# Sums of squares as two rounded products with ones in place of one full fp32 product

### Which function is being tuned?

```
def rms_norm_2(x, g):            # the same in rms_norm
    y = x * rsqrt(mean(x * x) + EPS)
    return y * g
...
q1 = rms_norm_2(q[..., 0, :], q_norm_g[i]);  k1 = rms_norm_2(k[..., 0, :], k_norm_g[i])
q2 = rms_norm_2(q[..., 1, :], q_norm_g[i]);  k2 = rms_norm_2(k[..., 1, :], k_norm_g[i])
o = diff_attention(q1, q2, k1, k2, v, lam)
```

### What does the change do?

Of the 37 sums of squares over a tile of 512 columns that `square_sum` makes, 24 are made in another way: the first norm, the feed-forward norm, and in each layer its first norm, all eight sums of queries and keys, the MLP's norm and the embedding gate's norm. VectorE rounds the squares to fp32r and subtracts (`sum_parts`), and TensorE runs two fp32r products with rounded ones, one on each part (`parts_sum`). The parts lie in tiles 8, 9 and 10 of `y_hi` and `y_lo`, which are free then. The other sums (four heads of retention, four of attention in each layer, the late final norm) stay as they were; the late norm gets a copy of one column to raise the semaphore. The sum at the start of the feed-forward part and of each MLP moves from behind the first unit to behind the second.

```
+        ones_r, ones2_r = sb("ones_r", [P, P], F32R), sb("ones2_r", [P, P], F32R)
+        norm_parts = [y_hi[:, 10, :], y_lo[:, 10, :]]
+        qk_parts = [[y_hi[:, 8 + i, :], y_lo[:, 8 + i, :]] for i in range(2)]
...
+            def parts_sum(dst=b_r1, w=ones_r, parts=norm_parts):
+                pe.wait_ge(squares_ready, sums.due())
+                pe.matmul(dst[:, :], w[:, :], parts[0], start=True, stop=False)
+                pe.matmul(dst[:, :], w[:, :], parts[1], start=False, stop=True)\
+                    .then_inc(square_sum_done, sump.up())
...
+            def sum_parts(src, parts):
+                V.wait_ge(vector_step, steps.now())
+                V.tensor_copy(parts[0], src).then_inc(vector_step, steps.up())
+                V.wait_ge(vector_step, steps.now())
+                V.tensor_tensor(parts[1], src, parts[0], ALU.subtract).then_inc(squares_ready, sums.up())
+                V.wait_ge(squares_ready, sums.now())
...
-                    if j == 0 and normed:
-                        square_sum()
+                    if j == 1 and normed:
+                        parts_sum()
...
                 def qk_in(j):
                     x, sq = value[j % 2], square[j % 2]
                     scaled(x, bank4(j), ul + L_QK, j)
-                    V.tensor_tensor(sq, x, x, ALU.mult).then_inc(squares_ready, sums.up())
-                    V.wait_ge(squares_ready, sums.now())
+                    V.tensor_tensor(sq, x, x, ALU.mult).then_inc(vector_step, steps.up())
+                    sum_parts(sq, qk_parts[j % 2])
```

More of the change, by code:

```diff
@@ L758, in next_y, with square_sum @@
                 pe.wait_ge(y_tile_ready, y_rdy.due())
-            def square_sum(dst=None, w=None, src=None):
+            def square_sum(dst, src):
                 pe.wait_ge(squares_ready, sums.due())
-                pe.matmul((b_r1 if dst is None else dst)[:, :], ones if w is None else w,
-                                  ssum[:, :] if src is None else src, start=True, stop=True)\
-                                      .then_inc(square_sum_done, sump.up())
+                pe.matmul(dst[:, :], ones, src, start=True, stop=True).then_inc(square_sum_done, sump.up())
+            def parts_sum(dst=b_r1, w=ones_r, parts=norm_parts):
[3 more added lines that the diff above has]
+                    .then_inc(square_sum_done, sump.up())
             def transposes(dst, src, n=QT):
@@ L812, in _ @@
             for j in range(4):
-                first_unit(j, next_a if j == 0 else None, square_sum if j == 2 else None)
+                first_unit(j, next_a if j == 0 else None, parts_sum if j == 2 else None)
             def hidden_unit(kv, q):
@@ L981, in _ @@
                     if j == 7:
-                        square_sum()
+                        square_sum(b_r1, ssum[:, :])
                     pe.wait_ge(probs_copied, ptr.due())
@@ L1050, in _ @@
                     unit(ul, j, 4, [bank4(j)], a_op(), 8,
-                         lambda k: square_sum() if (j, k) == (2, 2) else None)
+                         lambda k: parts_sum() if (j, k) == (2, 2) else None)
                 def attention_scores(s):
@@ L1089, in _ @@
                     unit(ul + L_QK, j, 4, [bank4(j)], a_op(), 8,
-                         lambda k, j=j: square_sum((b_r0, b_r1)[(j - 1) % 2], ones2, (tile_b, tile_c)[(j - 1) % 2])
+                         lambda k, j=j: parts_sum((b_r0, b_r1)[(j - 1) % 2], ones2_r, qk_parts[(j - 1) % 2])
                          if k == 3 and j > 0 else None)
@@ L1108, in mixed @@
                     if slot == 0:
-                        square_sum(b_r1, ones2, tile_c)
+                        parts_sum(b_r1, ones2_r, qk_parts[1])
                     elif slot % QT == 0:
-                        square_sum(b_r0)
+                        square_sum(b_r0, ssum[:, :])
                     if 2 <= slot <= 5:
@@ L1220, in square_tile @@
                 if k:
-                    ins = V.tensor_tensor(ssum[:, :], ssum[:, :], tmp, ALU.add)
+                    V.tensor_tensor(ssum[:, :], ssum[:, :], tmp, ALU.add).then_inc(vector_step, steps.up())
+                    V.wait_ge(vector_step, steps.now())
                     if last:
-                        ins.then_inc(squares_ready, sums.up())
-                        V.wait_ge(squares_ready, sums.now())
-                    else:
-                        ins.then_inc(vector_step, steps.up())
-                        V.wait_ge(vector_step, steps.now())
+                        sum_parts(ssum[:, :], norm_parts)
             def rms():
@@ L1272, in _ @@
                     ins.then_inc(vector_step, steps.up())
-            ins.then_inc(squares_ready, sums.up())
-            V.wait_ge(squares_ready, sums.now())
+            ins.then_inc(vector_step, steps.up())
+            V.wait_ge(ones_landed, 16)
+            V.tensor_copy(ones_r[:, :], ones).then_inc(vector_step, steps.up())
+            sum_parts(ssum[:, :], norm_parts)
             V.wait_ge(a_tile_ready, a_rdy.now())
@@ L1279, in _ @@
             V.wait_ge(constants_landed, 32)
+            V.tensor_copy(ones2_r[:, :], ones2).then_inc(vector_step, steps.up())
             V.wait_ge(parameters_landed, 16)
@@ L1907, in late_norm @@
                     if n < KD:
-                        square_tile(n, n == KD - 1)
+                        square_tile(n, False)
+                        if n == KD - 1:
+                            V.wait_ge(vector_step, steps.now())
+                            V.tensor_copy(ssum[:, 0:1], ssum[:, 0:1]).then_inc(squares_ready, sums.up())
+                            V.wait_ge(squares_ready, sums.now())
                     elif n == 15:
```

### Where does the old version spend its time?

One profiled execution on the slowest core, in us unless ns is written; L12 is line 12 of the kernel. 1 busy time (PEld: TensorE's weight loads), 2 busy tenths in 40 slices (PEclk: granted clock), 3 DMA queues, 4 the chain that ended last, 5 costly groups with the idle time before them and its releaser, 6 DMA issues.

```text
span 2661.5 us, 33228 instructions
## 1 busy us (share of the span) xinstructions
PE 2600.3 (98%) x11819; PEld 2083.7 (78%) x11819; DVE 1562.3 (59%) x2190; ACT 822.4 (31%) x1232; POOL 1521.0 (57%) x1820
## 2 busy tenths in 40 slices
PE   7999999999999999999999999999999999999999
PEld 6777777888888876678888888877667888888887
DVE  6666774388474769852575432657984237543265
ACT  5444444233222334433222111234443222211122
POOL 6634345567666753455566655764345556665576
PEclk9999999999999999999999999999999999999999
DMA  5311112222322231122223222232112222322223
GB/s 187 125 48 55 58 63 99 102 86 95 111 95 95 98 112 51 64 98 98 98 79 111 95 95 95 95 111 101 48 64 92 104 97 79 111 95 95 95 95 127
DMA packets 36832, 247.47 MB, mean 93 GB/s; under 512 B 4464, under 2 KB 4848, under 8 KB 7792
## 3 DMA queue, kind: packets, MB, share of 16 engines
q1 hardware_dynamic: 34704, 238.57, 25.3%
q10 hardware_dynamic: 2016, 7.35, 0.8%
HBM read 243.81 MB, written 2.10 MB: 92 GB/s over the span
## 4 chain that ended last, share of the span: by engine, by line
PE 79%; DVE 14%; ACT 2%; issue 1%; DVEq 0%; ACTq 0%
PE bank L728 13%; PE bank L730 13%; PE bank L729 13%; PE both L728 12%; PE both L730 12%; PE both L729 12%; DVE small L1371 1%; ACT prob L505 1%; PE bank L763 1%; DVE ssum L1761 1%; DVE prob L1783 1%; PE both L913 1%; DVE both L1364 1%; PE bank L899 1%; DVE prob L1780 1%
## 5 line engine op out<-in xcount | busy, mean ns | idle before, releaser
L333 POOL TENSOR_TENSOR w_lo<-raw,w_hi 128x256 fp32r<-128x256 f32 x1784 | 1498.7, 872 | 1050.0 <-ACT w_hi L390 1049.5
L390 ACT ACTIVATE w_hi<-raw 128x1024 fp32r<-128x1024 f32 x446 | 468.9, 1056 | 991.2 <-PE both L730 474.1
L728 PE MATMUL bank<-a_hi,w_hi 128*128 128x512 f32 x1352 | 553.6, 409 | 1.6 <-POOL w_lo L333 1.6
L730 PE MATMUL bank<-a_hi,w_lo 128*128 128x512 f32 x1352 | 529.1, 391 | 0.0
L729 PE MATMUL bank<-a_lo,w_hi 128*128 128x512 f32 x1352 | 528.8, 391 | 0.0
L728 PE MATMUL both<-a_hi,w_hi 128*128 128x512 f32 x848 | 335.2, 395 | 3.3 <-POOL w_lo L333 2.5
L730 PE MATMUL both<-a_hi,w_lo 128*128 128x512 f32 x848 | 330.2, 389 | 0.0
L729 PE MATMUL both<-a_lo,w_hi 128*128 128x512 f32 x848 | 330.0, 389 | 0.0
L728 PEld LDWEIGHTS bank<-a_hi,w_hi 128*128 128x128 f32 x1352 | 255.3, 189 | 63.5 <-issue 11.5
L729 PEld LDWEIGHTS bank<-a_lo,w_hi 128*128 128x128 f32 x1352 | 255.4, 189 | 56.1 <-issue 6.9
L730 PEld LDWEIGHTS bank<-a_hi,w_lo 128*128 128x128 f32 x1352 | 254.9, 189 | 55.1
(11 more groups left out here) (297 smaller groups left out, 3050.9 us busy)
## 6 DMA issues: line engine op xcount, KB each, us to landing
raw<-stream SPq DMA_DIRECT2D x223, 1024.0 KB, 4.8
h<-xT SPq DMA_DIRECT2D x8, 256.0 KB, 6.1
h<-xT ACTq DMA_DIRECT2D x1, 2048.0 KB, 7.5
outT<-h SPq DMA_DIRECT2D x8, 256.0 KB, 2.5
h<-decay ACTq DMA_DIRECT2D x1, 1024.0 KB, 4.9
h<-rope ACTq DMA_DIRECT2D x1, 1024.0 KB, 9.0
prob<-pT ACTq DMA_DIRECT2D x2, 512.0 KB, 3.3
par<-par ACTq DMA_DIRECT2D x2, 408.0 KB, 3.1
```

What stands on the lines that cost most here:

```text
L333: pool.tensor_tensor(w_lo[:, s, part], raw[:, s, part], w_hi[:, s, part], ALU.subtract).then_inc(lo_done, 1)
L390: act.activation(w_hi[:, s, cols], raw[:, s, cols], ACT.Copy).then_inc(hi_done, 1)
L728: pe.matmul(dst, w_hi[:, s, cols], rhs_hi(k), start=start and k == 0, stop=False)
L730: ins = pe.matmul(dst, w_lo[:, s, cols], rhs_hi(k), start=False, stop=stop and k == nk - 1)
```

### What were the times without the change?

| | us |
|---|---|
| median of 3 runs | 2661.84 (2660.43 to 2662.08) |
| the profiled execution | 2663.28 |
| its span in the profile | 2661.5 |

### What was predicted before the run?

TensorE, 98% busy, bounds most of the span, VectorE the query, key and mix chain. 22.6 + 3.3 + 1.2 - 0.4 + 1.2 + 0 + 1.7 = +29.6 on 2661.84 gives 2691 us, range 2672 to 2702.

### Faster or slower?

The kernel now needs 1.4% more time.

The changed kernel takes 2697.91 us (median of four runs, 2694.82 to 2701.73), the kernel before 2661.14 beside it. The ratio is 1.014, with a 95% interval of 1.0127 to 1.0152: slower, inside the range, 7 us above the predicted 2691. The profiled execution took 2694.82 with a span of 2692.9, 31.4 more than the span of before.

A forecast was written before the change was run, and what follows sets the result against it.

The forecast's parts named there:

- Which engine pays: Query and key units: VectorE's copy and subtraction, 2.0 us a sum, lengthen them; +11.3 a layer, +22.6 for both.
- both new operations fall wholly under GpSimd's work: Key units: copy and subtraction run beside GpSimd, so they take 2.0 us together, not 1.2.
- The working's 16.2: Queries and keys, per layer: time added by eight sums, written as 8 x 2.0, before what idle time absorbs.
- The saving: TensorE, each of 24 sums: two fp32r products cost 0.46 against 0.85 for fp32; 0.4 us saved, at most 9.6.
- sums of two products 0.23 apart: Sign expected in the new profile: each sum's two fp32r products start at the dense rate, 0.23 us apart.
- The mix stage: After each layer's keys: VectorE carries the chain, nothing takes the delay back. Rival that it does: 2665 to 2670, chance 0.06.
- one of the prediction's signs of being wrong: The prediction called itself wrong if a mix stage ends less late than it began.
- The embedding gate: Two sums: TensorE's third unit waits for VectorE's bank copies, some 2.9 idle; +1.6 us a layer, +3.3 in all.
- The second layer's norm and the first's: First norm of each layer: +1.2 us in the second, on VectorE's chain; -0.4 in the first, behind TensorE's work.
- The sums one unit later: Feed-forward start: TensorE waits 1.6 at the fourth unit, +1.2 us net; the two MLP starts taken as 0.
- The clock: TensorE: waits longer than 1.79 may bring half clock, 0 to 13.6 us; one place taken, +1.7.
- the eight places that the prediction named: Waits longer than 1.79: both gates, and in each layer the unit with the value copies and the last two sums.

The follow-up runs named there:

- the kernel with the late wait: Changed kernel with each query or key sum behind the seventh of eight steps of the next unit instead of the fourth: 2690.43 us, ratio 1.0108.
- queries and keys alone: Kernel before, with only the 16 sums of queries and keys in two parts: 2687.97 us, ratio 1.01.

### Why was the prediction right, and by how much it was off?

**Which engine pays.** Right. The queries and keys were put at +11.3 a layer; the traces show +11.9 and +12.9 up to the first mix steps. Each of these holds a stretch at clock 0.50, from 1011.8 in the first layer and from 1868.6 in the second, over which the same matmuls fall 1.6 further behind; less that, they are 10.3 and 11.3. The steps came mostly as written: results 7.75 apart (7.7 forecast) but for two intervals of 8.84 and 8.25, subtraction at 1.09 to 1.11 (1.1), idle times before the sums of the first layer of 0.67 and of 1.5 to 3.2 (1 to 3), ended by the subtraction. The Trainium skill, "SBUF — State Buffer", section "SBUF: two separate sides", would at its worst have had each operation wait for a whole instruction of GpSimd; the trace agrees that the two operations are slower beside GpSimd, with 0.84 for 0.43 and 1.09 for 0.69, and not that a whole quarter is added each time.

That the total fits so closely is in part luck, because two misses cancel. The first six sums of a layer cost 8.3 and 8.8 without the clock where 7.3 was put: at the fourth VectorE's multiplication itself took 1.21 for 0.69 (1.22 in the second layer). The last two cost 2.0 and 2.6 together where 4.0 was put, since "both new operations fall wholly under GpSimd's work" doesn't hold there: copy and subtraction took 0.43 and 1.18, then 0.43 and 0.69. The working's 16.2 is also 0.2 more than its 8 x 2.0.

**The saving.** Right in size where TensorE doesn't wait: one product at each sum shortens a unit by 0.65 (0.62 forecast), and the first two sums of the kernel with the late wait have their products 0.23 apart, 0.46 in all. In the changed kernel the sign "sums of two products 0.23 apart" failed at all 16 sums of queries and keys: behind a wait they are 0.33 to 0.34 apart, and 0.28 is saved instead of 0.4. There the saving has nowhere to go, because VectorE has no idle time left to give.

**The mix stage.** Right in what it says of the stage: it takes no delay back by its own work. By the letter one of the prediction's signs of being wrong came, since both stages end less late than they began, by 1.0 and 1.2; at each of them a stretch of 3.4 us at half clock less, worth up to 1.7, can account for that. The trace of queries and keys alone bears this out: there the first stage has such a stretch still, from 1147.1, and gives back less than 0.1.

**The embedding gate.** 2.9 of idle time forecast, 2.84 measured; +1.6 forecast, +1.6 measured in the second layer. In the first it is +3.1, because the wait was followed by 3.4 us at half clock, whose loss is at most 1.7.

**The second layer's norm and the first's.** +1.2 and -0.4 forecast, +1.2 and -0.4 measured.

**The sums one unit later.** Here a step failed: "VectorE starts its work on that part 5 us later, which four banks cover." The wait at the fourth unit came (0.91 idle, +0.7 net, where +1.2 was put), but the banks don't cover the rest. The chain that ended last runs through VectorE alone from its inversion of the root at 579.82 to the first down unit, where before it ran through TensorE: VectorE's backlog was carried on to that unit, which waits 0.94 for the subtraction of the gated product, and costs 1.4 there and 0.4 at the next. In the MLPs, put at 0, it is +0.8 each. Forecast for all three +1.2, measured +4.1 by the traces; the sum put back behind the first unit gains 3.9.

**The clock.** That longer waits would bring new half clock was right; that the term of 1.7 fits is luck. Of the eight places that the prediction named three show it in the profiled execution, where one was put: 3.4 us each from 1011.8, 1755.9 and 1868.6, up to 5.1 lost. Elsewhere there is less of it, so that all such stretches but the last only grew from 20.5 to 23.9 us, a balance worth 1.7. The row from which the price was taken didn't repeat either: the wait of 1.79 before 415.23 is 1.80 in the changed kernel, and no half clock follows. The four runs spread from 2694.82 to 2701.73, at mean granted clocks from 0.995 to 0.991. Four thousandths of 2700 us are some 22 us more at half clock, up to 11 lost; the runs differ by 7. But two runs with the same 0.994 lie 4.3 apart, which is more than the 2.7 of a thousandth. The longest runs have no trace, so where they lose it stays open, and that the clock makes the whole spread is not shown.

**The sum.** Against its own profiled execution the forecast was +29.6 and the measured +31.5: the later sums took 2.9 more than their term, queries and keys 2.2, the gates 1.4; the mix stages gave 2.2 back, 0.8 was gone before the feed-forward, and the clock's 1.7, a term by itself in the forecast, is inside these. Near as that is, it rests on misses that cancel, as said of the queries and keys and of the clock. By medians the loss is +36.8, since the profiled execution of the changed kernel lies 3.1 under its median and that of the kernel before 2.1 over its own.

### What carries over to other kernels?

A cheaper product is worth its saving only on the engine that ends the stage: before giving an engine two instructions to save another 0.4 us, read the second engine's idle time in that stage (here 0.5 to 0.8 us a unit) and take the instructions' durations beside its neighbours' work, not alone. If the rounded form can be written by the instruction that makes the value anyway, VectorE pays nothing for it, and the saving comes through, at the price of the low part. A sum moved later is late for everyone behind it: follow the backlog past the next unit, to the first place that waits for it.

### What was not expected of the hardware?

Twice the added work cost 57 us more, not 32. In that kernel TensorE's granted clock was 0.50 just when the rest of a unit stood behind the wait, so the engine that had waited became the late one: matmuls 0.43 apart instead of 0.23, and VectorE idle for 2.60.

The length of a wait alone doesn't tell whether half clock follows. In the changed kernel the 2.84 at the first layer's gate was followed by it and the 2.85 at the second layer's was not; the 3.15 before the sum at 986.24 was not, and the 3.15 before the same sum of the second layer was. Three rows of TensorE's timeline, the third the 1.80 named above:

```profile
1867.37 0.50 PE L771 MATMUL bank<-y_hi,ones_r 128*128 128x512 f32 x1 [3.15 <-DVE y_lo L1229]
...
2637.78 0.47 PE L731 MATMUL both<-y_hi,w_hi 128*128 128x512 f32 x1 [2.85 <-DVE m L1997]
...
414.50 0.50 PE L731 MATMUL both<-y_hi,w_hi 128*128 128x512 f32 x1 [1.80 <-DVE y_lo L1478]
```

The stretches by windows (span, busy by engine, granted clock, DMA): the first layer's gate, then those behind the three rows.

```profile
1755.90:1759.30 3.40, 3.22 (x8) 2.58 (x9) 1.32 (x3) 0.00 (x0) 3.40 (x5) 0.50 0.46 195
1868.60:1872.00 3.40, 3.40 (x9) 2.63 (x8) 2.86 (x2) 0.23 (x1) 0.00 (x0) 0.50 0.68 287
2637.70:2641.10 3.40, 3.32 (x15) 2.78 (x16) 1.47 (x3) 0.25 (x1) 3.36 (x5) 1.00 0.40 166
414.50:417.90 3.40, 3.40 (x15) 2.83 (x16) 3.40 (x5) 0.00 (x0) 0.00 (x0) 1.00 0.02 5
```

A multiplication whose two operands are the same tile and whose output is the rounded type took 0.69, as with an unrounded output: the rounding itself cost VectorE nothing.
